# More buffers for transposed rows, tile norms split over blocks, stores on another queue and a split last product in a gated-convolution, pooling and MLP layer

## The edit

Six things are changed. The buffers `HN` between norm and transpose go from two to four (for the first half they lie in four places of an area that is free then). The closing work of tiles 4 to 7 is split: the norm in the even blocks and the add and store in the odd blocks of the eight up blocks of half 1, in place of both in blocks 0 to 3. The add of tiles 0 to 3 moves from GpSimd to VectorE, and their stores from SyncE's queue to ScalarE's. The x1 rows of tiles 12 to 15 get fixed places inside the activation area, loaded early in the last down stage, and the tiles of half 1 close in another order. The very last product (tile 15) is split into 320 and 192 columns in two banks. The steps at which sums of the down weights are formed move, and `Arena` tries 160 placements and keeps that with the least weighted lateness of loads.

```diff
--- before.py
+++ after.py
@@ -272,7 +272,7 @@
 
 
 class Arena:
-
+    TRIALS = 160
 
     def __init__(self, steps, needs, fixed):
         first, last = {}, {}
@@ -280,13 +280,28 @@
             for key in st["w"]:
                 first.setdefault(key, s)
                 last[key] = s
+        keys = sorted(first, key=lambda k: first[k])
+        best = None
+        for trial in range(self.TRIALS):
+            plan = self.place(keys, first, last, needs, fixed, trial)
+            if plan is not None and (best is None or plan[0] < best[0]):
+                best = plan
+        assert best is not None, "no room"
+        self.cost, self.off, self.at = best
+        for s in self.at:
+            self.at[s].sort(key=lambda x: x[0])
+
+    @staticmethod
+    def place(keys, first, last, needs, fixed, trial):
         blocks = [(a // UNIT, -(-(a + n) // UNIT), f, l) for a, n, f, l in fixed]
-        self.off, self.at = {}, {}
+        off, at, cost, state = {}, {}, 0, trial * 7919 + 17
         top = AR_BYTES // UNIT
-        for key in sorted(first, key=lambda k: first[k]):
+        for key in keys:
             need = needs[key]
             n, early = -(-need["n"] // UNIT), need.get("early", 0)
             f, l, lead = first[key], last[key], need.get("lead")
+            state = (state * 1103515245 + 12345) % (1 << 31)
+            how = (state >> 16) % 4 if trial else 0
             best = None
             starts = sorted({0} | {b[1] for b in blocks} | {b[0] - n for b in blocks})
             for c in starts:
@@ -302,18 +317,20 @@
                             break
                 if free is None or free > f:
                     continue
-                cand = (max(0, free - f + lead), -free, c) if lead is not None else (free, 0, c)
+                late = max(0, free - f + lead) if lead is not None else free
+                cand = (late,) + ((-free, c), (c, 0), (-c, 0), (-free, -c))[how if lead is not None else 1]
                 if best is None or cand < best[0]:
                     best = (cand, c, free)
-            assert best is not None, ("no room", key, f, l)
+            if best is None:
+                return None
             _, c, free = best
             if lead is not None:
+                cost += (100 * max(0, free - f + lead) // max(lead, 1)) ** 2 * need.get("cost", 1)
                 free = max(free, f - lead)
-            self.off[key] = c * UNIT
-            self.at.setdefault(free, []).append((f, key))
+            off[key] = c * UNIT
+            at.setdefault(free, []).append((f, key))
             blocks.append((c, c + n, free, l))
-        for s in self.at:
-            self.at[s].sort(key=lambda x: x[0])
+        return cost, off, at
 
 
 def build_program():
@@ -465,7 +482,12 @@
         XR_OFF = o
         XR = [arv(o + i * 4096, F32, [D]) for i in range(3)]
         MT = arv(o + 12288, F32, [D])
-        HN = [arv(o + 16384 + i * 2048, BF16, [D]) for i in range(2)]
+        HN = [arv(o + i, BF16, [D]) for i in (16384, 18432, 30720, 32768)]
+        HN0 = [arv(O_PL + i * 2048, BF16, [D]) for i in range(4)]
+
+        def hn_buf(i):
+            return HN0[i % 4] if i < 6 else HN[i - 6] if i < 8 else HN[i % 4]
+
         GPM = arv(o + 20480, F32, [D])
         JUNK_S = arv(o + 24576, BF16, [D])
         G2R = arv(o + 26624, F32, [D])
@@ -828,8 +850,8 @@
             ss = stat()
             P.act(JUNK_S, x1, AF.Square, accum_out=ss, name="sq_x1")
             rstd_from(ss)
-            P.stt("dve", HN[i % 2], x1, ss, G2R, ALU.mult, ALU.mult, name="hn")
-            P.dma_t("sp", htile(i), HN[i % 2], "tr%d" % (i % 2))
+            P.stt("dve", hn_buf(i), x1, ss, G2R, ALU.mult, ALU.mult, name="hn")
+            P.dma_t("sp", htile(i), hn_buf(i), "tr%d" % (i % 4))
             if i + 3 < NT:
                 load_xr(i + 3)
 
@@ -909,8 +931,8 @@
         SEQ = [[(p, q) for p in PRODS for q in range(4)],
                [(p, q) for p in (4, 3, 5, 1, 7) for q in range(4)] + [(p, q) for q in range(4) for p in (2, 6)]]
         FIN = [{(2, q): [q] for q in range(4)},
-               {(7, 1): [8], (7, 2): [9], (7, 3): [10], (2, 0): [11], (2, 1): [12], (6, 1): [16], (2, 2): [13],
-                (2, 3): [14]}]
+               {(7, 1): [8], (7, 2): [9], (7, 3): [10], (2, 0): [11], (6, 0): [12], (2, 1): [16], (6, 1): [13],
+                (6, 2): [14]}]
         SAMPLE = {3: ("x1", 1, "="), 4: ("x2", 0, "="), 2: ("xs", 0, "+"), 5: ("xs", 1, "+")}
         HIGH = AR_BYTES
         O_S1, O_S2, O_C1 = HIGH - 16384, HIGH - 32768, HIGH - 49152
@@ -932,7 +954,13 @@
                 P.tt("dve", dst, dst, src, ALU.subtract, name="c-")
 
         def xl(i):
-            return arv(W.off[("xl", i)], F32, [D])
+            if i in XLA:
+                n = (O_A + 1024 + 2304 * (16 + 4 * (i - 12))) // 2
+                return bass.AP(AR, n, [[AR_BYTES // 2, 128], [1152, 4], [1, 512]]).bitcast(F32)
+            return arv(W.off[("xl", i)], F32, [D]).rearrange("p (a b) -> p a b", b=256)
+
+        def quarters(v):
+            return v.rearrange("p (a b) -> p a b", b=256)
 
         def crow(half, i):
             l = i - HBASE[half] // 128
@@ -940,26 +968,41 @@
                 return arv(O_CS, F32, [D])
             return arv(O_C[half][l // 4], F32, [4, D])[:, l % 4, :]
 
-        def down_out(half, i):
+        def down_norm(half, i):
             c = crow(half, i)
             ss = stat()
             P.act(JUNK_D, c, AF.Square, accum_out=ss, name="sq_mlp")
             rstd_from(ss)
             P.stt("dve", c, c, ss, GPO, ALU.mult, ALU.mult, name="mlpn")
-            P.tt("pool" if i < 4 else "dve", c, c, xl(i), ALU.add, name="y")
-            P.dma("sp", ydst(i), c, "y%d" % i, name="ystore", is_output=True)
-
-        def tail_out(half, i, b, s0):
+
+        def down_add(half, i):
             c = crow(half, i)
-            lo, hi = c[:, 0:512], c[:, 512:1024]
-            s1 = stat()
-            P.tt("dve", hi, PS[:, b, :], hi, ALU.add, name="c+")
-            P.act(JUNK_D[:, 512:1024], hi, AF.Square, accum_out=s1, name="sq_l1")
+            P.tt("dve", quarters(c), quarters(c), xl(i), ALU.add, name="y")
+            P.dma("act" if i < 4 else "sp", ydst(i), c, "y%d" % i, name="ystore", is_output=True)
+
+        def down_out(half, i):
+            down_norm(half, i)
+            down_add(half, i)
+
+        def tail_out(i, banks, parts):
+            c = crow(1, i)
+            s0 = stat()
+            P.act(JUNK_D[:, 0:512], c[:, 0:512], AF.Square, accum_out=s0, name="sq_l0")
+            P.ts("dve", s0, s0, 1.0 / D, EPS, ALU.mult, ALU.add, name="s0e")
+            P.tt("dve", c[:, 0:512], c[:, 0:512], GPO[:, 0:512], ALU.mult, name="gp0")
+            for n, (b, (lo, hi)) in enumerate(zip(banks, parts)):
+                v = c[:, 512 + lo:512 + hi]
+                s1 = stat()
+                P.tt("dve", v, PS[:, b, 0:hi - lo], v, ALU.add, name="c+")
+                P.act(JUNK_D[:, lo:hi], v, AF.Square, accum_out=s1, name="sq_l1")
+                P.tt("dve", v, v, GPO[:, 512 + lo:512 + hi], ALU.mult, name="gp1")
+                if n == 0:
+                    P.stt("dve", s0, s1, 1.0 / D, s0, ALU.mult, ALU.add, name="s1e")
             P.act(s1, s1, AF.Sqrt, bias=s0, scale=1.0 / D, name="sqrt_l")
-            P.tt("dve", hi, hi, GPO[:, 512:1024], ALU.mult, name="gp1")
             P.add("dve", lambda e: e.reciprocal(s1, s1), reads=[s1], writes=[s1], name="rstd")
-            for hh, (v, q) in enumerate(((lo, "sp"), (hi, "act"))):
-                P.stt("dve", v, v, s1, xl(i)[:, hh * 512:(hh + 1) * 512], ALU.mult, ALU.add, name="yl")
+            for hh, q in enumerate(("sp", "act")):
+                v = c[:, hh * 512:hh * 512 + 512]
+                P.stt("dve", quarters(v), quarters(v), s1, xl(i)[:, 2 * hh:2 * hh + 2, :], ALU.mult, ALU.add, name="yl")
                 P.dma(q, ydst(i)[:, hh * 512:(hh + 1) * 512], v, "yl%d" % hh, name="ystore", is_output=True)
 
         HB = [[HV[1][:, 4 * k:4 * k + 4, 512 * t:512 * t + 512] for t in range(2)] for k in range(2)]
@@ -1071,8 +1114,7 @@
                 if b < 7:
                     wsum(b + 1, 2)
                     wsum(b + 1, 3)
-                if b < 4:
-                    down_out(0, 4 + b)
+                (down_add if b % 2 else down_norm)(0, 4 + b // 2)
 
             def s3():
                 for pr in range(2):
@@ -1085,9 +1127,10 @@
             nxt = [("up", 1, b + 1)] if b < 7 else []
             step(base, s0)
             step(base + nxt, s1)
-            step(base + nxt + ([("xl", 4 + b)] if b < 4 else []), s2)
+            step(base + nxt + ([("xl", 4 + b // 2)] if b % 2 else []), s2)
             step(base, s3)
 
+        XLA = (12, 13, 14, 15)
         for i in range(NT):
             loads[("xl", i)] = dict(n=4096, lead=6)
 
@@ -1135,7 +1178,7 @@
                     last = half == 1 and p == 6 and q == 3
                     if half == 0 and p == 6:
                         w += [("up", 1, 0)]
```

(33 more changed lines are left out.)

## The computation

```python
def layer(x, conv_buf, pool_buf, start_pos, ...):
    h = rmsnorm(x, g_pre_mix)
    p = h @ w_in                         # 1024 -> 6144: xv, B, C, u, two gates
    ya, conv_new = short_gated_conv(xv, bg, cg, conv_buf, w_conv)
    ya = ya @ w_out_conv
    yb, pool_new = multiscale_pool(u, pool_buf, start_pos, w_pool_group, pool_scale)
    gates = jax.nn.sigmoid((gate_pre + b_gate).astype(jnp.float32)).astype(x.dtype)
    merged = gates[..., :D_MODEL] * ya + gates[..., D_MODEL:] * yb
    x = x + rmsnorm(merged @ w_o, g_post_mix)
    h2 = rmsnorm(x, g_pre_mlp)
    f = jnp.square(jax.nn.relu(h2 @ w_up)) @ w_down      # 1024 -> 4096 -> 1024
    x = x + rmsnorm(f, g_post_mlp)
    return x, conv_new, pool_new
```

## Baseline

| | |
|---|---|
| time before, median of 3 runs | 975.62 us |
| the profiled execution: time | 975.46 us |
| the profiled execution: span of the slowest core (core 2) | 974.4 us |
| spans of cores 0 to 7 | 959.4, 964.8, 974.4, 958.3, 970.3, 959.8, 973.7, 958.0 us |
| mean granted TensorE clock, cores 2 and 6 | 0.989 |
| mean granted TensorE clock, the other cores | 0.991 to 0.994 |
| TensorE (PE) busy, core 2 | 938.7 us (96%) |
| VectorE (DVE) busy | 643.1 us (66%) |
| ScalarE (ACT) busy | 353.8 us (36%) |
| GpSimd (POOL) busy | 60.7 us (6%) |

### Its profile

How to read it: one execution, slowest core, us unless ns; L and a number is a source line. 1 busy time by engine, 2 the same in 40 slices (tenths; PEclk the granted TensorE clock), 3 DMA queues, 4 the chain that set the end, 5 groups by cost and what they waited for, 6 DMA issues and landing times.

```text
span 974.4 us, 15606 instructions; the slowest of 8 cores (958.0 to 974.4 us)
## 1 busy us (share of the span) xinstructions
PE 938.7 (96%) x5142; PEld 458.5 (47%) x5142; DVE 643.1 (66%) x1012; ACT 353.8 (36%) x705; POOL 60.7 (6%) x102
## 2 busy tenths in 40 slices
PE   7799999999999989999999999999989899999996
PEld 5555444444554544454544444444434445544442
DVE  4568877784777746788645556553684887662587
ACT  3445332233344425333344444411103656631032
POOL 2301010100000000000000000000040000000000
PEclk9999999999999999999999999999998999999998
DMA  9999989798687999755738565555683676033683
GB/s 181 214 248 196 183 157 190 144 197 182 130 198 154 100 146 218 164 115 119 171 70 150 130 151 109 178 178 149 181 215 104 156 149 165 33 106 120 189 273 153
DMA packets 67614, 155.12 MB, mean 159 GB/s; under 512 B 22480, under 2 KB 37072, under 8 KB 65232
## 3 DMA queue, kind: packets, MB, share of 16 engines
q0 software_dynamic: 13104, 57.15, 36.6%
q1 hardware_dynamic: 54144, 96.68, 34.4%
q10 hardware_dynamic: 288, 0.30, 0.1%
HBM read 173.11 MB, written 33.69 MB: 212 GB/s over the span
## 4 chain that ended last, share of the span: by engine, by line
PE 80%; DMA 8%; DVE 4%; issue 4%; ACT 3%; POOL 0%; DVEq 0%; ACTq 0%; SPq 0%; POOLq 0%
PE PS L144 80%; DMA AR<-AR 4%; ACT AR L161 2%; DVE AR L164 2%; DVE AR L174 2%; DMA AR<-wd_d 2%; DMA AR<-x_p 1%; DMA AR<-w_a 1%; ACT WPG L161 0%; PE PS L148 0%; POOL AR L164 0%; POOL AR L129 0%; DVEq L229 0%; DVE STAT L433 0%; ACTq L229 0%
## 5 line engine op out<-in xcount | busy, mean ns | idle before, releaser
L144 PE MATMUL PS<-AR 128*128 128x512 bf16 (+1 forms) x4904 | 916.4, 349 | 17.0 <-DVE AR L164 6.5
L144 PEld LDWEIGHTS PS<-AR 128*128 128x128 bf16 x4904 | 440.8, 99 | 482.0 <-issue 28.9
L164 DVE TENSOR_TENSOR AR<-AR 128x512 bf16<-128x512 f32 (+13 forms) x350 | 262.8, 780 | 57.6 <-ACT AR L161 37.0
L164 DVE TENSOR_TENSOR AR<-PS,AR 128x512 f32<-128x512 f32 (+1 forms) x234 | 145.3, 644 | 134.0 <-PE PS L144 93.6
L161 ACT ACTIVATE AR<-PS 128x512 f32<-128x512 f32 (+2 forms) x217 | 126.6, 606 | 258.3 <-PE PS L144 242.7
L161 ACT ACTIVATE AR<-AR 128x1024 bf16<-128x1024 f32 (+3 forms) x122 | 93.3, 771 | 147.6 <-DVE AR L164 124.4
L161 ACT ACTIVATE AR<-PS,CS 128x512 f32<-128x512 f32 (+1 forms) x80 | 48.9, 621 | 76.7 <-PE PS L144 70.1
L174 DVE SCALAR_TENSOR_TENSOR AR<-AR,CS 128x512 f32<-128x512 f32 (+1 forms) x80 | 53.7, 671 | 31.6 <-ACT AR L161 14.4
L161 ACT ACTIVATE AR<-AR,CS 128x512 f32<-128x512 f32 (+1 forms) x40 | 26.3, 658 | 100.4 <-DVE AR L164 84.0
L174 DVE SCALAR_TENSOR_TENSOR AR<-AR,STAT 128x1024 bf16<-128x1024 f32 (+2 forms) x35 | 47.8, 1368 | 14.4 <-DMA AR<-AR 10.2
L433 DVE RECIPROCAL STAT<-STAT 128x1 f32<-128x1 f32 x50 | 7.9, 158 | 42.6 <-ACT STAT L161 42.5
(11 more groups left out here) (43 smaller groups left out, 135.6 us busy)
## 6 DMA issues: line engine op xcount, KB each, us to landing
AR<-wd_d SPq DMA_DIRECT2D x56, 512.0 KB, 4.8
AR<-x_p SPq DMA_DIRECT2D x32, 512.0 KB, 9.3
AR<-w_up POOLq DMA_DIRECT2D x16, 1024.0 KB, 10.3
wd_d<-AR SPq DMA_DIRECT2D x16, 896.0 KB, 8.1
AR<-w_m POOLq DMA_DIRECT2D x16, 768.0 KB, 13.4
x_d<-AR SPq DMA_DIRECT2D x17, 512.0 KB, 3.1
AR<-x_d SPq DMA_DIRECT2D x17, 512.0 KB, 6.6
AR<-w_dn POOLq DMA_DIRECT2D x16, 512.0 KB, 12.4
```

The lines of the kernel that those rows point to most:

```text
L144: return self.add("pe", lambda e: e.matmul(out, lhsT, rhs, start=start, stop=stop, skip_group_check=skip), reads=[lhsT, rhs], writes=[out] ...
L164: return self.add(eng, lambda e: e.tensor_tensor(out, in0, in1, op), reads=[in0, in1], writes=[out], name=name)
```

## Expected

TensorE was taken to bound the kernel. Core 2: 974.4 - 8 - 3 - 4 - 0.3 = 959 us; fast cores 954, core 4 about 962; as the slowest core counts, 961 us, between 952 and 970.

## On the chip

Run time went down by 0.6%.

The changed kernel takes 968.02 us (median of 20 runs) against 974.03 us of the kernel before in the same comparison; the ratio is 0.994, with a 95% interval of 0.9924 to 0.9955. The forecast was 961 us, between 952 and 970. The time lies inside that range, but the gain is 6 us where 14.6 us were forecast.

A forecast was written before the change was run, and what follows sets the result against it.

The forecast's parts named there:

- first term of the sum: Down weights: with stores on ScalarE's queue the load goes out earlier, up to 8 us on cores 2 and 6.
- the four adds: Adds VectorE takes over, costing it 4 x 1.22 us, covered by its slack in the down stage, without GpSimd beside it.
- strongest way to a slower time: New places and issue steps make down-weight or x1 loads late elsewhere, two or more 8 us stalls, all cores: 980 us.
- The second term: Transposed rows: four buffers remove VectorE's stand behind a transpose near 362 us, 3 us on the slow cores.
- The third term: Up blocks: splitting closing norm and add removes TensorE's waits for ScalarE, 5.5 us in all; counted 4 us, every core.
- The fourth term: Split last product: shortens two VectorE operations and adds weight loads, about -0.3 us.
- The premise of the sum: TensorE, busy 96% of core 2, bounds the kernel; only its waits, clock and the tail can give time back.

## Looking back

### Why the prediction had the right direction and too large a gain

The measured gain is 6 us, where 14.6 us were forecast. The main cause: the change itself brought new waits of TensorE for down weights, 7.6 us on core 2 and 12.0 us on core 4 where there had been 4.6 and 2.2, and 0.9 to 12.0 us on all eight cores where five had next to none (0.4 us at most). A second profile of the changed kernel has 1.2 to 8.2 us. With two small moves that take these waits away, one 1 MB load held back and four loads of x1 rows issued later, the kernel takes 959.3 us against 964.6 us of the changed kernel on the same chip, and 972.5 us of the kernel before: 13.2 us, so the forecast gain is then nearly all there.

The step that failed is the first term of the sum. The prediction said that with the stores on ScalarE's queue the down-weight load goes out earlier, which is worth up to 8 us on the two slow cores (4.6 us of wait and 3.6 us of lowered clock) and nothing on the cores that end first. In the profile the wait in this place went from 4.6 to 7.1 us on core 2 and from 4.2 to 6.3 on core 6, and the clock of core 2 from 720 to 760 us from 0.91 to 0.88.

Two things were wrong in it. The load went out hardly earlier. Before the change it was issued 12.0 to 12.3 us before TensorE came to stand for it (the three cores that waited); after it, 12.9 us (cores 0, 1 and 3, which wait only there). Core 4 has 17.6 us (707.1 to 724.7), but 3.3 us of them are a wait for the load before it. SyncE no longer stood behind the store, but in the chain of waits of core 4 the load is issued right behind VectorE's add of a tile (705.64 us, for 1.24 us; the load at 707.05). And the time to land was taken as fixed: it rose from 16.8 to 21.4 us on core 2 and from 14.1 to 21.7 on core 4.

The queue was not without effect: with these stores alone put back on SyncE's queue, the changed kernel takes 975.0 us instead of 968.0, and every core waits 6.0 to 10.4 us. But that belongs to the changed kernel; in that run the last load but one goes out 3.6 us later against TensorE's work, and the second load of up weights some 3 us earlier.

What lengthened the landing is the other traffic. While core 4's last down-weight load travels (707 to 729 us), the up weights take 61% of the DMA engines' time, SyncE's queue 18% and the stores' queue 17%. With the second 1 MB load of up weights held until the down weights are in, and nothing else changed, the last down-weight load lands in 11.3 us instead of 21.7, no core waits for down weights there, and the kernel takes 963.1 us. The ratio of that run, 0.990, has an interval that overlaps with that of the changed kernel, 0.994; the time is settled by the run with both moves. With the adds of tiles 0 to 3 alone put back on GpSimd, which issues the loads of up weights, that second load goes out at 718.7 us instead of 712.8, and the waits in this place fall to at most 1.5 us. The third queue (the stores on ScalarE's) is not the cause by itself, since it was in use in both of these runs. The Trainium skill, page "DMA: Bandwidth & Descriptors", section "Queues, rings and completion order", says that each DMA engine takes turns between the queues that have work for it, a packet at a time. The trace agrees as far as three queues were served together here (2.14, 0.88 and 1.47 MB in 22 us), none in full before another. By that rule the early issue of a 1 MB load on another queue costs the waited-for one its share, whichever went out first.

Why the landing became longer than before the change is shown less well. The move of the adds is not the whole of it: the second load of up weights had gone out 8.4 to 8.7 us before TensorE stood in the kernel before (cores 2, 4 and 6), and goes out 7.2 us before in the changed one (cores 0, 1 and 3), so it is not earlier. What did move is the first load of up weights. On core 2 it had gone out at 703.9 us and landed in 9.6 us, before the last down-weight load went out at 714.9. In the changed kernel it goes out at 701.9 us on this core and takes 16.9 us. So it travels beside the down-weight load issued at 706.3, and then the second one comes on top. No run changed the first load's moment by itself.

The prediction counted the four adds as free, because VectorE had slack in the down stage and would be rid of GpSimd beside it. VectorE did have the slack: no core of the changed kernel waits for it from 690 to 762 us. But within the changed kernel the adds on GpSimd would have held back its next load, by about 5 us, and this was not looked for.

The prediction's strongest way to a slower time was late loads "at another point", two or more stalls of 8 us on all cores and 980 us. It came true in kind and not in size: one came, near 935 us, on six cores, of 0.6 to 4.3 us. There the load of the x1 rows of tile 12 had been put between the last two loads of down weights. With those rows loaded two steps later the wait is 0 on all cores.

The second term, 3 us for four buffers in front of the transposes, was right in kind and too small. TensorE had waited 5.2 us on core 2 for VectorE between 200 and 560 us, 3.1 of them while VectorE stood for a transpose, and 5.2 to 6.0 us on the three slowest cores; it waits there no more on any of these, nor in the profiles of the variants but on two cores of one run (3.0 and 7.8 us). That the whole of it belongs to the buffers was not tried by itself.

The third term, 4 us for splitting the closing of a tile over two up blocks, was right in kind and a little small: the four waits for ScalarE, 5.5 us in all on each of the eight cores, are gone on all of them, and on core 4 TensorE waits for nothing between 740 and 850 us. This too stands on the traces of the two kernels, not on a run of its own.

The fourth term, 0.3 us for the split last product, did not show, and the end of the kernel got longer. From the last matmul to the end of the span it was 8.1 to 8.2 us on every core before (966.3 to 974.4 on core 2). It is 8.2 to 10.6 us after, 8.2 only on core 4 (963.7 to 971.9), which lost most to late loads, and 10.0 on core 2; with both moves it is 10.8 to 11.2 us. The premise of the sum, that TensorE bounds the kernel, fails there: before, the chain that ends last stayed on TensorE up to its last matmul (on core 2, 966.3 us), while in the changed kernel it passes to VectorE and ScalarE, which close the last tiles, at 941.2 us on core 4 and already at 921.0 us on the fastest core. Whether the new order of closing or the split product does it was not tried.

In sum, for core 2: 974.4 less 5.5 (ScalarE) and 5.4 (VectorE, 6.5 to 1.1), less 0.7 (two small waits, 8.7 to 8.0), plus 3.0 (down weights, 4.6 to 7.6) and 1.9 (the longer end), is 967.7 us; the trace has 967.0. For core 4 the same sum (970.3 less 5.5 and 7.1, plus 0.8, 9.8 and 0.1) gives 968.4 us, and the trace has 971.9. The 3.5 us left over may be the clock's: it fell from 1.00 to 0.92 between 720 and 760 us and from 1.00 to 0.89 between 920 and 950 us, which was not separated from the rest.

The prediction's own figures for core 4 do not meet: 970.3 less 3, 4 and 0.3 is 963.0, where it says 962 and then forecasts 961 for the slowest core. Next to the error of the first term this is small. That the measured 968 us lies inside the stated range is partly luck, as a gain in the first term was replaced by a loss. What the new placement of buffers and the moved sums do to the moments of the loads was not tried by itself.

### What to carry to other kernels

When an operation is moved off an engine that also issues loads, look at which loads stand behind it: they can start earlier (here by about 5 us, between the changed kernel with the adds on VectorE and with them on GpSimd), and the transfer that the matmuls wait for may be the one that pays. When one wait in front of a load's issue is taken away, look for the next one: here it was the add itself. A load's lead is worth something only with its landing time beside it, and that has to be read as a function of what else travels in the same microseconds. Order the issues by need, and hold a large load with slack behind the small one that is needed first: here one such dependency took away waits of 2.6 to 7.6 us on seven of eight cores (0.9 on the other), at the price of new waits of 1.9 us on one core and at most 0.8 us on the others. Compare moments against the work of TensorE and on the same core: a core that has stood earlier shows every later event late.

### What the runs showed of the hardware

A transfer of 512 KB of down weights landed in 5.4 us before the up weights had started, in 11.3 us beside one load of up weights and the stores, and in 21.7 us beside two such loads (a third went out 3.2 us before it landed), all on core 4. A load of up weights landed in 7.7 to 9.6 us when it was in before the last down-weight load went out (the kernel before, first load of up weights, all cores), and in 15.0 to 16.9 us when it travelled beside that load (the changed kernel). The software queue, which carries the up weights and converts them from float32 to bf16 on the way, took the larger share of the engines' time for its bytes: 60.6% for 2.14 MB, against 34.4% for the 2.35 MB of the two hardware queues in the same 22 us.

A wait of TensorE cost more than itself where the clock fell with it. From 720 to 760 us, before the change, the two cores that waited 4.2 and 4.6 us for down weights had a mean granted clock of 0.91, and the one that waited 2.2 us had 1.00. In the first profile of the changed kernel six cores with 3.5 to 7.6 us of such waits had 0.88 to 0.96, and two with 0.9 and 2.6 us had 1.00. With both moves, and so without the waits, core 2 has 1.00 from 700 to 760 us. By the 40 us from 720 on, at 0.92 on core 4, an estimate of the cost is 3.2 us beside the wait. It is not regular: near 935 us a wait of 3.6 us left 1.00 on one core (the stores back on SyncE's queue), and one of 2.0 us went with 0.94 on another (the changed kernel).
